# Attention steps dealt out anew, routing steps reordered, and the residual's PSUM layout changed in one fused decoder layer

## What was changed

In the attention loop TensorE does 8 steps of the V projection in j = 0, 3 in j = 1 and none in j = 2 (4, 4 and 3 before); head turns 6 to 11 are dealt as one in j = 2, one in j = 3, two in j = 4 and two in j = 5 (two, two, one, one before); the special order of j = 2 is gone, the second V tile leaves PSUM in j = 1, and the turns of a pair's probabilities stand before the second head turn. After attention, tile 0's turn stands before the last part of the output projection and its logits before tile 1's turn; VectorE forms tile 0's turned copy before tile 1's residual. `start_output` reads its moving operand from SBUF contiguously in rows of 64 and writes PSUM with a stride of 8 elements, where it read with a stride of 128 elements and wrote contiguously; one of its four calls moves ahead of tile 1's logits. The matmuls that only keep TensorE busy are 3 and 8 instead of 5 and 5.

```diff
--- before.py
+++ after.py
@@ -317,7 +317,7 @@
         PAIRS = H
 
 
-        TURNS_IN = ((4,), (5,), (6, 7), (8, 9), (10,), (11,))
+        TURNS_IN = ((4,), (5,), (6,), (7,), (8, 9), (10, 11))
 
         def sums(m):
 
@@ -654,16 +654,12 @@
                     for n in TURNS_IN[j] if j < len(TURNS_IN) else ():
                         if n % 2 == 0:
                             head_turned(act, n)
-                    if j == 2:
-                        moba_v(1)
                     exponential(2 * j + 1)
-                if j == 0:
-                    moba_v(0)
-                if j == 2:
-                    head_pT(act, 3)
+                if j < 2:
+                    moba_v(j)
                 if j >= 2:
                     squared(j - 2)
-                if j != 2 and 1 <= j <= PAIRS:
+                if 1 <= j <= PAIRS:
                     head_pT(act, 2 * j - 1)
             step(act.activation(st[:, 156:157], eps[:, 0:1], ACT.Sqrt))
             act.wait_ge(s["ssq_done"], 1)
@@ -824,7 +820,7 @@
             pe_.wait_ge(s["headT_act"], 2)
             pe_.wait_ge(s["headT_dve"], 2)
             score_bank = (0, 1, 6)
-            V_SLICES = (((0, 4, 5, KT), (1, 5, 0, 1)), ((1, 5, 1, 5),), ((1, 5, 5, KT),))
+            V_SLICES = (((0, 4, 5, KT), (1, 5, 0, 5)), ((1, 5, 5, KT),))
 
             def scores(j):
 
@@ -891,16 +887,13 @@
                 if j < len(V_SLICES):
                     for part in V_SLICES[j]:
                         project(3, *part)
-                if j == 2:
-                    turn(2)
-                    turn(3)
                 if j >= 2:
                     values(j - 2)
+                if 1 <= j <= PAIRS:
+                    turn(2 * j - 2)
+                    turn(2 * j - 1)
                 if len(turns) > 1:
                     head_turn(turns[1])
-                if j != 2 and 1 <= j <= PAIRS:
-                    turn(2 * j - 2)
-                    turn(2 * j - 1)
                 if j == 6:
                     project_out(1, 0, 0, 7)
                 if j == 7:
@@ -924,34 +917,42 @@
             pe_.wait_ge(s["pT_even"], H)
             pe_.wait_ge(s["pT_odd"], H)
             project_out(0, 1, 0, 2)
-            project_out(0, 1, 1, 3)
-
-            for t in range(NT):
+
+            def input_turn(t):
+
                 pe_.wait_ge(s["x1_ready"], 2 * t + 2)
                 for hf in range(2):
                     for k in range(4):
                         ins = pe_.transpose(B[((1, 7), (0, 6))[t][hf]][:, k * P:(k + 1) * P], xn[:, t, 4 * hf + k, :], ident)
                     ins.then_inc(s["hT_done"], 1)
-            pe_.wait_ge(s["wr_in"], 32)
-            for t in range(NT):
+
+            def logits(t):
+
                 pe_.wait_ge(s["h2T_ready"], 2 * t + 2)
                 for k in range(KT):
                     ins = pe_.matmul(B[(7, 4)[t]][:, 0:NG + NE], actT[:, k, t * P:(t + 1) * P], w_r[:, k, :], start=(k == 0), stop=(k == KT - 1))
                 ins.then_inc(s["logit_done"], 1)
 
+            input_turn(0)
+            project_out(0, 1, 1, 3)
+            pe_.wait_ge(s["wr_in"], 32)
+            logits(0)
+            input_turn(1)
+
             tri = const[:, CR:CR + P]
             acc = [[B[2 * t + hf] for hf in range(2)] for t in range(NT)]
 
             def start_output(t, hf):
 
-                pe_.matmul(acc[t][hf][:, :].rearrange("p (n k) -> p n k", k=KT), ident,
-                           xn[:, t, :, 64 * hf:64 * hf + 64].rearrange("p k n -> p n k"), start=True, stop=False,
+                pe_.matmul(acc[t][hf][:, :].rearrange("p (n k) -> p k n", k=KT), ident,
+                           xn[:, t, :, 64 * hf:64 * hf + 64], start=True, stop=False,
                            skip_group_check=True).then_inc(s["acc_ready"], 1)
 
+            start_output(0, 1)
+            logits(1)
             start_output(0, 0)
-            start_output(0, 1)
             start_output(1, 0)
-            keep_busy(5, 5)
+            keep_busy(3, 5)
             pe_.wait_ge(s["const_in"], 16)
             pe_.wait_ge(s["rank_in"], 1)
             pe_.matmul(B[6][:, 0:NE], tri, m01[:, 0, :], start=True, stop=True)
@@ -961,7 +962,7 @@
             pe_.matmul(B[5][:, 0:NE], ones[:, :], m01[:, 1, :], start=False, stop=True).then_inc(s["totals_done"], 1)
 
             start_output(1, 1)
-            keep_busy(5, 4)
+            keep_busy(8, 4)
 
             def gather(part):
 
@@ -1233,22 +1234,18 @@
                 if j < PAIRS:
                     mask_max(2 * j)
                     mask_max(2 * j + 1)
-                if j in (1, 5):
+                if j in (1, 3):
                     head_turned(dve, TURNS_IN[j][0])
                 if j < PAIRS:
                     inverse(2 * j)
-                if j == 2:
-                    head_pT(dve, 2)
-                    inverse(5)
-                    head_turned(dve, 7)
                 if j >= 2:
                     mixed(j - 2)
-                if j != 2 and j < PAIRS:
+                if j < PAIRS:
                     inverse(2 * j + 1)
-                if j == 3:
-                    head_turned(dve, 9)
-                if j != 2 and 1 <= j <= PAIRS:
+                if 1 <= j <= PAIRS:
                     head_pT(dve, 2 * j - 2)
+                if j in (4, 5):
+                    head_turned(dve, TURNS_IN[j][1])
                 if j in (6, 7):
                     raw_evac(j - 6, 7)
                 if j == 8:
```

## The program it belongs to

```
h = rms_norm(x); proj = h @ w_in
q_lat, kv_lat, k_pe, mq, mk, mv = split(proj)
o_a = causal_attention(rope(rms_norm(q_lat @ w_q_up)), ...)     # 8 MLA heads
o_b = causal_attention(rope(rms_norm(mq)), rope(rms_norm(mk)), mv)   # 8 MoBA heads
x = x + concat(rms_norm(o_a), rms_norm(o_b)) @ w_out
h2 = rms_norm(x)
g = top1(softmax(h2 @ w_rg + b_rg)); e = top2 of (h2 @ w_re + b_re) inside group g
x = x + sum over the 2 experts of weight * (silu(h2 @ w_gate[e]) * (h2 @ w_up[e])) @ w_down[e]
```

## The kernel as it stood

| what | before |
|---|---|
| median of 3 runs (lowest, highest) | 366.81 us (366.29, 368.23) |
| profiled execution's own time; its span | 366.42 us; 364.4 us |
| mean granted TensorE clock | 0.969 |
| PE busy, whole span | 335.3 us (92%) |
| DVE, ACT, POOL busy | 146.6, 108.9, 61.7 us |
| chain that ended last, by engine | PE 67%, DMA 19%, DVE 6%, ACT 3% |
| 82 to 100 us (attention): PE, POOL busy; DMA share | 15.74, 12.29 us; 0.94 |
| 100 to 123.9 us (attention and output projection): PE busy; DMA share | 23.90 us; 0.53 |
| 134.3 to 146 us (turn, logits, routing): PE busy; DMA share | 11.15 us; 1.02 |
| 146 to 156 us (ranks, gather, first expert): PE busy; DMA share | 10.00 us; 0.48 |
| 200 to 364 us (experts): PE busy; DMA share | 142.95 us; 0.93 |

### One profiled run, no edit

One profiled execution on the slowest core, in us unless ns is written; L12 is line 12 of the kernel. 1 busy time (PEld: TensorE's weight loads), 2 busy tenths in 40 slices (PEclk: granted clock), 3 DMA queues, 4 the chain that ended last, 5 costly groups with the idle time before them and its releaser, 6 DMA issues.

```text
span 364.4 us, 6134 instructions
## 1 busy us (share of the span) xinstructions
PE 335.3 (92%) x2256; PEld 191.8 (53%) x2256; DVE 146.6 (40%) x436; ACT 108.9 (30%) x291; POOL 61.7 (17%) x117
## 2 busy tenths in 40 slices
PE   8999999598999999999999999999896797598794
PEld 8544455356654446856556574565452363263552
DVE  3002756856843456326525234352251161135213
ACT  4006255445732026033132231413111221122210
POOL 0061956355773000000000000400000000000000
PEclk9999999989999998999999999999898799989998
DMA  8899500008961999579999999999999999999913
GB/s 302 323 416 417 208 0 2 1 2 322 383 235 32 420 426 419 202 273 387 417 420 422 421 420 419 418 414 416 416 419 420 416 416 419 418 419 416 411 57 120
DMA packets 26681, 117.37 MB, mean 322 GB/s; under 512 B 5664, under 2 KB 6176, under 8 KB 18464
## 3 DMA queue, kind: packets, MB, share of 16 engines
q1 hardware_dynamic: 26224, 116.81, 79.4%
q10 hardware_dynamic: 432, 0.22, 0.2%
HBM read 115.97 MB, written 1.05 MB: 321 GB/s over the span
## 4 chain that ended last, share of the span: by engine, by line
PE 67%; DMA 19%; DVE 6%; ACT 3%; issue 2%; POOL 2%; SPq 1%; DVEq 0%; ACTq 0%; POOLq 0%
DMA ring<-in_w_up 19%; PE bank L1014 12%; PE bank L881 8%; PE bank L765 7%; PE bank L1041 6%; PE bank L970 5%; PE bank L1024 5%; PE bank L1052 5%; PE bank L772 4%; PE bank L746 3%; PE bank L947 2%; PE bank L796 1%; ACT zone L639 1%; PE bank L939 1%; PE bank L802 1%
## 5 line engine op out<-in xcount | busy, mean ns | idle before, releaser
L1014 PE MATMUL bank<-ring,x_sb 128*32 128x512 f32 x432 | 56.9, 648 | 12.9 <-DMA ring<-in_w_up 12.9
L1422 DVE COPY zone<-bank 32x256 f32<-32x256 f32 x64 | 26.7, 417 | 72.8 <-PE bank L1041 72.3
L715 ACT COPY zone<-bank 128x512 f32<-128x512 f32 x32 | 18.7, 585 | 78.0 <-PE bank L1014 76.3
L1024 PEld LDWEIGHTS bank<-const,zone 128*128 128x128 f32 x256 | 31.6, 191 | 14.3 <-ACT zone L715 9.8
L1024 PE MATMUL bank<-const,zone 128*128 128x32 f32 x256 | 33.0, 273 | 2.1 <-ACT zone L715 2.1
L706 ACT COPY zone<-bank 32x256 f32<-32x256 f32 x64 | 23.3, 364 | 32.7 <-PE bank L1041 32.3
L970 PE MATMUL bank<-zone,actT 128*128 128x128 f32 x256 | 32.3, 280 | 0.0
L1041 PE MATMUL bank<-ring,zone 128*32 128x256 f32 x432 | 30.2, 399 | 1.7 <-DVE zone L1415 1.7
L970 PEld LDWEIGHTS bank<-zone,actT 128*128 128x128 f32 x256 | 29.8, 192 | 3.1 <-issue 2.2
L772 PE MATMUL bank<-ring,actT 128*128 128x512 f32 x64 | 29.9, 614 | 0.0
L1014 PEld LDWEIGHTS bank<-ring,x_sb 128*32 128x32 f32 x432 | 12.3, 113 | 33.2 <-issue 17.1
(11 more groups left out here) (211 smaller groups left out, 390.5 us busy)
## 6 DMA issues: line engine op xcount, KB each, us to landing
ring<-in_w_gate SPq DMA_DIRECT2D x27, 1024.0 KB, 17.6
ring<-in_w_up SPq DMA_DIRECT2D x27, 1024.0 KB, 20.0
ring<-in_w_down SPq DMA_DIRECT2D x27, 1024.0 KB, 17.8
ring<-in_w_in SPq DMA_DIRECT2D x8, 512.0 KB, 11.2
ring<-in_w_out SPq DMA_DIRECT2D x2, 2048.0 KB, 19.7
ring<-in_w_in SPq DMA_DIRECT2D x8, 464.0 KB, 8.4
zone<-in_w_gate SPq DMA_DIRECT2D x2, 1024.0 KB, 10.5
zone<-in_w_up SPq DMA_DIRECT2D x2, 1024.0 KB, 13.2
```

Of the source, the lines that this page charges most:

```text
L715: act.copy(u_sb, B[5][:, :]).then_inc(s["u_ready"], 1)
L1014: ins = pe_.matmul(B[5][C * j:C * j + C, :].rearrange("p (g n) -> p g n", g=2), xg[:, k, C * i:C * i + C], weights[:, k, :, :], start=(k < ...
L1024: ins = pe_.matmul(B[6][:, C * c:C * c + C], u_sb[:, P * c:P * c + P], const[:, CS:CS + C], start=True, stop=True)
L1422: ins = dve.tensor_copy(y_sb[C * i:C * i + C, 256 * q:256 * q + 256], B[7][C * q:C * q + C, 0:256])
```

## On the chip

Change in run time: -1.3%.

| | before | after |
|---|---|---|
| median (lowest, highest), 4 runs each | 367.52 us (366.29, 368.35) | 362.29 us (360.53, 364.13) |
| profiled execution's own time; span | 366.42 us; 364.4 us | 364.13 us; 362.1 us |
| mean granted TensorE clock, profiled | 0.969 | 0.964 |
| PE busy | 335.3 us | 332.9 us |

The ratio is 0.9872, 95% interval 0.9838 to 0.9905: 3.5 to 6.0 us less, a gain of 1.3% that is clear of the scatter. The kernel before was timed once more for this comparison, so its median is 367.52 us and not 366.81. Further down, the attention part alone has a median of 364.65 us over nine executions, and its ratio leaves out the two slowest (366.63 and 367.04 us), which were over 1.5% above its fastest. The profiled execution of the changed kernel is the slowest of its four. The other three took 360.53, 361.76 and 362.83 us, at mean clocks of 0.978, 0.972 and 0.976.

A forecast was written before the change was run, and what follows sets the result against it. The prediction took TensorE to bound the kernel up to the first expert, whose up product restarts the weight stream. 366.8 less 2.5 for routing and 2.0 for attention gave 362.3 us, range 359.6 to 366.4.

The forecast's parts named there:

- what TensorE gains ahead of the first up product reaches the end: Up to the first expert: weight stream runs dry at 146 us, restarts with its up product; stream and end shift alike.
- the strided read makes start_output slow, and a call in the new form takes 0.86 us instead of 1.78: Routing: start_output's strided SBUF read causes its 1.78 us a call; the new form takes 0.86, as a contiguous matmul does.
- a strided PSUM write costs as much as the strided read, or twice that: Routing, start_output: equal cost loses about 1.5 us, time about 363.8, chance 1 in 4; twice ends near 369, 1 in 10.
- the worse case: Routing: strided PSUM write costs twice the strided read, 3.6 us a call, some 7 us over four calls; chance 1 in 10.
- tile 0's turn ahead of the last projection delays tile 1's logits by 0.9 us: Routing: tile 0's turn, now ahead of the last projection, delays tile 1's residual and logits by about 0.9 us; net 2.5.
- 7.0 us from the logits to the gather: Routing: 4.0 us to the mask, 0.7 to the ranks, 2.3 to the one-hot; 7.0 instead of 10.4, 3.4 gained.
- 2.0 us for attention, as some head turns come later: Attention: V steps moved into j = 0's wait give up to 3.5 us; other engines' pace and later head turns leave 2.0.

## Looking back

### Why the prediction was right, and which of its terms were off

The prediction was 362.3 us, from 366.8 less 2.5 for routing and 2.0 for attention. The change measured 362.29 us, ratio 0.9872. That they agree to a hundredth is chance: the kernel before came out at 367.52 us in the comparison, 0.7 above the number that the sum started from, and the gain was 5.2 us and not 4.5. What the traces bear out is the two gains, about 2 us each.

**The main cause.** The first up product, with which the experts' weight stream starts again, waits for a chain of work that runs mostly through TensorE, and through ScalarE, VectorE and GpSimd in the middle of attention. Two stretches of that chain got shorter: attention, 30.92 to 27.56 us with that part of the change alone, and routing, 54.23 to 51.99 us where the clock stayed up.

- Attention: V projection steps moved from where later pairs waited behind them into j = 0, where TensorE had stood idle 2.95 us for VectorE's first maximum. With the attention part of the change alone the time was 364.65 us against 367.44 (ratio 0.9893), and the stretch from the first mask to the output projection went from 30.92 to 27.56 us. Of these 3.4 us, at least 1.2 are clock: in the profiled execution before, the idle time was followed by a granted clock of 0.74, and four V steps took 4.66 us that take 3.44 at 1.00. The new order gave at most 2.1. In both profiled executions with the old V steps the clock was low behind that idle time; in all six with the new ones there was no such idle time and the clock was 1.00.
- Routing: from the output projection to the first up product it was 54.23 us before. The same routing code as in the changed kernel took 51.99 us in an execution whose clock was full throughout, and 53.62 us in the profiled execution of the changed kernel, whose clock fell. Before, 0.2 of the 2.2 us were clock, at the end of the logits. With the strided read put back into the changed kernel it was 53.64 us, its clock full but for the start, where one part of the output projection took 3.72 instead of 3.44. So at a full clock some 1.4 us are the worth of the new layout of `start_output` (the four matmuls that load the residual into PSUM), and some 0.7 that of the new order and the new count of keep-busy matmuls, which no run took apart.

At a full clock on both sides these come to 2.1 us each, some 4.2 together, an estimate from these rows. The difference of the medians is 5.2 us, with an interval of 3.5 to 6.0. The rest is of the size of one low-clock stretch: the profiled execution before had lost 1.2 and 0.2 us to them ahead of the first up product, that of the changed kernel, with low-clock stretches at 94 to 97 and at 145 to 148 us, about 3.3 us, and so it shows only 1.8 and 0.6 us of gain. The other three executions of the changed kernel had mean clocks of 0.972 to 0.978, against 0.964 in the profiled one, and the kernel before had 0.951 to 0.971 in the 19 executions that were timed with the experiments. That the median gain has such a clock part is likely, but these executions were not profiled.

**Step: what TensorE gains ahead of the first up product reaches the end.** Right in the main, not to the microsecond. From the first up product to the last one that waited for weights were 162.4 us before and 161.9 after. With the old head turns under the changed kernel the first up product came at 147.48 us instead of 154.61 before, and that last one at 310.56 instead of 317.01: of 7.1 us, 6.5 arrived there and 4.9 at the end of the span, most of the rest because eight keep-busy matmuls near the end took 3.49 instead of 1.98 us. From the first up product to the end were 208.2 to 212.0 us over all eight profiled executions (209.8 before), though their code is the same there. One profiled execution cannot show a gain of 2 us at the end.

**Step: the strided read makes start_output slow, and a call in the new form takes 0.86 us instead of 1.78.** Right in the mechanism. With the strided read a call took 1.77 us at a clock of 0.52 and 1.79 at 1.00. With the contiguous read and the strided PSUM write it took 0.90 to 0.94 us at 1.00, but 1.74 at 0.52. The forecast did not have the second half of that: in a low-clock stretch the new form gains nothing. With the layout alone, three of the four calls fell into such a stretch. These three gained 0.1 us together, the fourth 0.85.

**Rival: a strided PSUM write costs as much as the strided read, or twice that.** It did not: 0.94 us for a call that stands alone and 0.90 each for two in a row, against 0.86 for a contiguous matmul of the same size. (The price of the worse case was also too low: 3.6 us a call are 2.7 above the 0.86 in the forecast, 11 us over four calls and not 7, less what the waits hide.) The Trainium skill, "SBUF — State Buffer", section "Door 1: The DMA port swizzle", says of SBUF that each access that crosses to a new 16-byte line pays a penalty; the 1.77 us for a read with a stride of 128 float32 agree. It also says that any non-contiguous PSUM access slows matmuls significantly; here a stride of 8 float32 on the PSUM side costs 0.04 to 0.08 us of 0.86, and the measurement decides.

**Step: tile 0's turn ahead of the last projection delays tile 1's logits by 0.9 us.** Wrong in size. From the output projection's first part to the end of the logits were 40.27 us before, 0.2 of them clock, and 40.31 after: at a full clock the delay is some 0.2 us. Tile 0's turn cost its time there, but tile 0's logits left the end of the line and gave most of it back.

**Step: 7.0 us from the logits to the gather.** This term was too small. It counted the routed mask, the ranks and the one-hot matrix (which token goes to which expert), and left out what stands in TensorE's order between the rank matmuls and the gather, the matmuls that collect the experts' tokens: one `start_output` (0.94 us) and 8 keep-busy matmuls, 1.78 us at a full clock and 3.30 at 0.50. It was 8.10 us at a full clock and 9.62 in the profiled execution; without the 8 it was 7.33. Taking them out did not pay: the gather then ran at a clock of 0.69 and took 5.46 us instead of 3.57, and the time stayed at 362.31 us.

**Step: 2.0 us for attention, as some head turns come later.** Right in both parts, and in size for the order: at most 2.1 us. The V steps, with the special order of j = 2 gone, shorten the stretch by 4.4 us (30.92 to 26.49, with the old head turns left in place), 1.2 of them clock. The new dealing of the head turns gives back 1.0, as the scores of j = 6 wait 1.54 us for the last turn's copy instead of 0.78. With those turns put back the kernel took 361.0 us, ratio 0.9811 (0.9771 to 0.9852), against 0.9872 (0.9838 to 0.9905). What the forecast did not have is the low clock behind the idle time, which went away with it.

So 1.1 us too little between logits and gather was set off, for the most part, by 0.7 us of the logits' delay that did not come, and the clock stood in no term: neither what the kernel before lost by it nor what the changed one did. The sum was right partly by that.

**What stays open.** What makes the granted clock fall. In four of five executions with the new attention and the new head turns it fell between 92 and 98 us or in routing or both, and in one of them in neither. Ahead of the scores of j = 6 TensorE stood idle 1.54 us in all five, and the clock fell behind that wait in three. In routing, the wait of 1.66 us for the mask was followed by a full clock in one execution and by a fall in two, in one of these after a second wait of 1.01 us. With the wait filled by keep-busy matmuls the clock stayed full, in one execution only. In the kernel before it fell in routing after idle times of only 0.36 and 0.19 us.

### What to carry to other kernels

Deal work of the bottleneck engine into the place where it stands idle waiting for another engine's first result, and read from the chain where that work stood before: here 3 us of idle time in the first step made room for what paid about half of the change. Work that others wait for (here the head turns that feed later scores) should stay early even when that makes a step uneven: here the late turns cost 1.0 us. When a TensorE stretch is priced, count everything in its program order, the matmuls that compute nothing too, and price it at both clock levels: here the gain of the faster access pattern existed only at the higher one. Read the granted clock of a stretch before its duration is taken for a price.

### What the runs showed of the hardware that was not expected

- A matmul of 128x512 float32 whose moving operand is read with a stride of 128 elements takes 1.77 us at a granted clock of 0.52 and 1.79 us at 1.00: its time does not follow TensorE's clock. With a contiguous read and a PSUM stride of 8 elements it takes 1.74 and 0.90 to 0.94 us.
- A kernel's profile can differ from its median by the clock alone: the same attention code took 27.5 us in two executions and 28.9 to 29.2 us in three, the latter with a granted clock of 0.5 for a little over 3 us (in the changed kernel from 93.8 to 97.0 us).
- The keep-busy matmuls of 128x128 float32 take 0.22 us each at 1.00 and 0.41 at 0.50.
